# 512-column products in a mixer and two plain fp32 output units in a short convolution

## The edit

In the mixer, the units of all inputs but `k_g` and `q_g` now hold 512 rows of 512 columns. Two units of a pair, j = 0 and 1, are the two halves of the contraction: `half_piece` runs 4 x 3 matmuls with 512 columns for each, into one bank, and only after j = 1 is the bank read, by one 512-column copy or activation, or by two rotations. The order of the pieces, the place of the tree steps among them, the order in which the ring's slots are used and the points from which the three late raw slots may be filled change with it. In the short convolution the output units of groups 1 and 3 become plain: no split of the unit or of its part of h, and `project_plain` in the place of `project`.

```diff
-MIX = [("k_g", 0), ("q_g", 0), ("q_r", 0), ("q_r", 1), ("v_g", 0), ("k_r", 0), ("v_g", 1), ("k_r", 1),
-       ("r_g", 0), ("v_r", 0), ("r_g", 1), ("g_r", 0), ("g_r", 1), ("v_r", 1)]
+MIX = [("k_g", 0), ("q_g", 0), ("q_r", 0), ("q_r", 1), ("v_g", 0), ("v_g", 1), ("k_r", 0), ("k_r", 1),
+       ("r_g", 0), ("r_g", 1), ("v_r", 0), ("v_r", 1), ("g_r", 0), ("g_r", 1)]
+NARROW = ("k_g", "q_g")
+SC_PLAIN = (1, 3)
...
+RAW_ORDER = (2, 3, 0, 1, 6, 8, 4, 7, 5)
+HI_FIRST, HI_ORDER = (4, 2, 3, 0, 1), (4, 2, 3, 0, 5, 6, 1)
...
+    order = [("k_g", 0, c) for c in range(NC)] + [("q_g", 0)] + window("q_r")
+    for name, c in [("v_g", 0), ("v_g", 1), ("k_r", 0), ("v_g", 2), ("k_r", 1), ("v_g", 3), ("k_r", 2), ("k_r", 3)]:
+        order += chunk(name, c)
+    order += window("r_g") + chunk("v_r", 0) + window("g_r")
+    for c in range(1, NC):
+        order += chunk("v_r", c)
...
-    tree_at = order.index(("k_r", 0, 2))
-    for n in range(2 * NC):
-        after.setdefault(order[tree_at + n], []).insert(0, ("tree", n))
+    tree_at = order.index(("v_g", 1, 2))
+    for n, at in enumerate((0, 1, 2, 4, 5, 6, 8, 10)):
+        after.setdefault(order[tree_at + at], []).insert(0, ("tree", n))
...
-            elif n >= U_FFN[0] and slots is RAW_SLOT:
-                e.wait_ge(piece_done, len(pieces))
-            elif n >= U_FFN[0]:
+            elif slots is RAW_SLOT and slots[n] >= RING:
+                e.wait_ge(piece_done, len(pieces) if slots[n] == RING + 1 else first_half_used)
+            elif slots is HI_SLOT and n >= U_FFN[0]:
...
+            def half_piece(b, j, un, c0, n_rows):
+
+                wait_split(e, un)
+                if b >= PROJ and not j:
+                    e.wait_ge(piece_free[b % PROJ], b // PROJ)
+                wh, wl = parts(un, XK)
+                c = slice(c0 % XHALF, c0 % XHALF + n_rows)
+                for k in range(XK):
+                    kk = XK * j + k
+                    mm = products(ps[0:n_rows, b % PROJ, :], xp_hi[:, c0 // XHALF, kk, c], xp_lo[:, c0 // XHALF, kk, c], wh[:, k, :], wl[:, k, :],
+                                  kk == 0, kk == KD - 1)
+                mm.then_inc(piece_done, 1)
...
-                    e.wait_ge(h_ready, N_MIXOUT + h_splits(GROUP["sc"] + j - SC_LAG))
-                    project(un, h_hi, h_lo, 2 * (j - SC_LAG), KD, 2)
+                    g = GROUP["sc"] + j - SC_LAG
+                    if plain_group[g]:
+                        e.wait_ge(sem("h_whole"), g + 1)
+                        project_plain(un, 2 * (j - SC_LAG), KD)
+                    else:
+                        e.wait_ge(h_ready, N_MIXOUT + h_splits(g))
+                        project(un, h_hi, h_lo, 2 * (j - SC_LAG), KD, 2)
...
+                for i in range(2):
+                    link(rotate(kr_tok[:, c, 256 * i:256 * i + 256], piece_no[p], place[p], i, P, c))
...
-                split_to(un + (AHEAD if j < N_GROUPS - 1 else AHEAD - 2))
+                split_to(un + AHEAD - max(0, j + 3 - N_GROUPS))
...
-                parts_of_h(g, j)
+                if not plain_group[g]:
+                    parts_of_h(g, j)
```

More of the change, by code:

```diff
@@ L99, with sc_out_units @@
 PLAIN_GROUPS = (3, 6, 9, 10)
[L100 to L108, removed]
+SC_PLAIN = (1, 3)
+def sc_out_units():
+    at, out = U_SC, []
+    for j in range(N_GROUPS + SC_LAG):
+        at += 3 * (j < N_GROUPS)
+        if j >= SC_LAG:
+            out.append(at)
+            at += 1
+    return out
+PLAIN = {ffn_out_units(l)[i] for l in range(DEPTH) for i in PLAIN_GROUPS} | {sc_out_units()[j] for j in SC_PLAIN}
 def unit_before(slots, n):
@@ L118, in turn_of, with hi_slot @@
     return sum(slots[m] == slots[n] for m in slots if m <= n)
-RAW_SLOT = slots_of(RING, RING_LATE, 2, list(range(N_UNITS)))
-HI_SLOT = slots_of(HI, HI_LATE, HI, [n for n in range(N_UNITS) if n not in PLAIN])
+RAW_ORDER = (2, 3, 0, 1, 6, 8, 4, 7, 5)
+HI_FIRST, HI_ORDER = (4, 2, 3, 0, 1), (4, 2, 3, 0, 5, 6, 1)
+def hi_slot(m):
+    m -= N_MIX
+    return (m + N_MIX) % HI if m < 0 else HI_FIRST[m] if m < HI else HI_ORDER[(m - HI) % HI_LATE]
+RAW_SLOT = {n: n % RING if n < N_MIX else RAW_ORDER[(n - N_MIX) % RING_LATE] for n in range(N_UNITS)}
+HI_SLOT = {n: hi_slot(m) for m, n in enumerate(n for n in range(N_UNITS) if n not in PLAIN)}
 def splits_up_to(n):
@@ L223, in mix_steps, with chunk, window @@
 def mix_steps():
[L225 to L232, removed]
+    def chunk(name, c):
+        return [(name, 0, c), (name, 1, c)]
+    def window(name):
+        return [(name, 0), (name, 1)]
+    order = [("k_g", 0, c) for c in range(NC)] + [("q_g", 0)] + window("q_r")
[4 more added lines that the diff above has]
+        order += chunk("v_r", c)
     unit = {p: MIX.index(p[:2]) for p in order}
@@ L237, in mix_steps @@
         ("k_g", 0, 1): [("low_rank", 1), ("split", 3)],
[L238 to L246, removed]
+        ("k_g", 0, 2): [("gates",), ("split", 4), ("gates_pre",)],
@@ L247, in mix_steps @@
+        ("q_g", 0): [("split", 5)],
+        ("q_r", 0): [("split", 6), ("gates_ln",)],
+        ("q_r", 1): [("gates_sum",)],
+        ("v_g", 0, 0): [("turn_kq",), ("split", 8), ("tree_diff",)],
+        ("v_g", 1, 1): [("suffix",), ("prefix_keys",)],
+        ("k_r", 0, 0): [("tree_exp",)],
+        ("k_r", 1, 0): [("tree_mul", 0)],
+        ("k_r", 1, 1): [("turn_ret", "q_r")],
         ("r_g", 1): [("turn_ret", "k_r")],
-        ("v_r", 0, 1): [("turn_keys_g",), ("ret_scores",)],
+        ("v_r", 0, 0): [("turn_keys_g",), ("ret_scores",)],
@@ L249, in mix_steps @@
         ("g_r", 0): [("gla_out",)],
-        ("v_r", 0, 2): [("gla_norm",)],
-        ("g_r", 1): [("gla_inc",)],
-        ("v_r", 1, 0): [("turn_mix", 0)],
-    }
-    tree_at = order.index(("k_r", 0, 2))
-    for n in range(2 * NC):
-        after.setdefault(order[tree_at + n], []).insert(0, ("tree", n))
-    states_from = {"v_g": order.index(("k_r", 0, 1)), "v_r": order.index(("r_g", 1))}
+        ("v_r", 0, 1): [("gla_norm",)],
+        ("v_r", 1, 1): [("gla_inc",)],
+        ("v_r", 0, 2): [("turn_mix", 0)],
+    }
@@ L258, in mix_steps @@
+    tree_at = order.index(("v_g", 1, 2))
+    for n, at in enumerate((0, 1, 2, 4, 5, 6, 8, 10)):
+        after.setdefault(order[tree_at + at], []).insert(0, ("tree", n))
+    states_from = {"v_g": order.index(("v_g", 0, 2)), "v_r": order.index(("r_g", 1))}
     steps = [("low_rank", 0), ("split", 2)]
     tail = []
-    done = 7
+    done = 8
     for n, p in enumerate(order):
         steps.append(("pre" if p[0][0] in "kv" else "win",) + p + (unit[p],))
-        while tail and n >= states_from[tail[0][1]]:
+        while tail and n >= states_from[tail[0][1]] and n != len(order) - 2:
@@ L264, in mix_steps @@
             steps.append(tail.pop(0))
-        if p[0][0] == "v":
-            tail.append(("state",) + p)
+        if p[0][0] == "v" and p[1]:
+            tail += [("state", p[0], 0, p[2]), ("state", p[0], 1, p[2])]
         steps.extend(after.get(p, []))
-        if n < len(order) - 1 and end[done - HI] < n and first.get(done, len(order)) - n <= EARLY:
+        if n < len(order) - 1 and end[unit_before(HI_SLOT, done)] < n and first.get(done, len(order)) - n <= EARLY:
             done += 1
@@ L350, in build @@
         a_lr = sb("a_lr", [P, T])
-        v_tok = sb("v_tok", [P, 3, 256])
+        v_tok = sb("v_tok", [P, 2, 512])
         la_win, cum = sb("la_win", [P, GG, TP]), sb("cum", [P, GG, TP])
@@ L422, in build @@
         PROJ = 3
+        place, n_full = {}, 0
+        for p in pieces:
+            place[p] = n_full
+            n_full += p[1] in NARROW or p[2]
         STARTERS = 28
@@ L435, in build @@
         plain_group = [i in PLAIN_GROUPS for i in range(NQ)]
-        plain_group = plain_group + [False] * N_GROUPS + plain_group
+        plain_group = plain_group + [j in SC_PLAIN for j in range(N_GROUPS)] + plain_group
         def h_splits(g):
@@ L445, in wait_piece, with whole @@
         def wait_piece(e, *key):
-            n = next(m for p, m in piece_no.items() if p[:-1] == key)
+            n = next(m for p, m in place.items() if p[:-1] == key)
             e.wait_ge(piece_free[n % PROJ], n // PROJ + 1)
+        def whole(name, j):
+            return name in NARROW or j == 1
         def bank_free(e, g):
@@ L455, in bank_free @@
             elif NQ <= g < NQ + N_GROUPS:
-                e.wait_ge(h_ready, N_MIXOUT + h_splits(g))
+                e.wait_ge(sem("h_whole"), g + 1)
             else:
@@ L460, in bank_free @@
                 e.wait_ge(sem("last_made%d" % l), i + 1)
+        first_half_used = 1 + max(n for p, n in piece_no.items() if p[1] == "v_r" and p[3] < NC // 2)
         used = [None] * N_UNITS
@@ L584, in _ @@
             e.wait_ge(sem("gla_row_loaded"), 16)
-            for j in range(2):
-                wait_piece(e, "win", "r_g", j)
+            wait_piece(e, "win", "r_g", 1)
             e.tensor_tensor(z_r["r_g"][:, :, :], z_r["r_g"][:, :, :], bc(gla_g[:, :], 1, GH), ALU.mult).then_inc(sem("gla_gained"), 1)
```

(109 more changed lines are left out.)

## The computation

```python
z = x @ w_mix_in            # q_g, k_g, v_g, a_lr, r_g, q_r, k_r, v_r, g_r
log_a = log_sigmoid(a_lr @ w_gate_up + b_gate) / 16
o_g, s_gla = chunked_gated_linear_attention(q_g, k_g, v_g, log_a, s_gla)
o_r, s_ret = chunked_gated_linear_attention(rotary(q_r), rotary(k_r), v_r, log_gamma, s_ret)
y = concat(rms_head_norm(o_g) * silu(r_g), group_norm(o_r) * silu(g_r)) @ w_mix_out

gate_b, gate_c, h = split(x @ w_sc_in, 3)             # short convolution
conv, s_conv = causal_dwconv(gate_c * h, s_conv, w_dw, b_dw)
y = (gate_b * conv) @ w_sc_out

a, g = split(causal_dwconv(x @ w_ffn_in), 2)          # feed-forward, D_FF = 2816
y = (silu(g) * a) @ w_ffn_out
```

## The kernel as it stood

| | |
|---|---|
| Median of 3 runs | 433.54 us (432.51 to 433.93) |
| Profiled execution | 434.34 us, span of its slowest core 432.6 us |
| TensorE busy | 415.4 us (96%), 2472 matmuls |
| VectorE busy | 347.6 us (80%) |
| ScalarE busy | 268.5 us (62%) |
| DMA | 114.61 MB, mean 265 GB/s |
| Low part of a unit, VectorE, one | 2286 ns |
| Leading part of a unit, ScalarE, one | 1914 ns |
| Chain that ended last | TensorE 55%, VectorE 33%, DMA 5% |

### Its profile

One profiled execution on the slowest core, in us unless ns is written; L12 is line 12 of the kernel. 1 busy time (PEld: TensorE's weight loads), 2 busy tenths in 40 slices (PEclk: granted clock), 3 DMA queues, 4 the chain that ended last, 5 costly groups with the idle time before them and its releaser, 6 DMA issues.

```text
span 432.6 us, 6462 instructions; the slowest of 8 cores (429.4 to 432.6 us)
## 1 busy us (share of the span) xinstructions
PE 415.4 (96%) x2472; PEld 301.4 (70%) x2472; DVE 347.6 (80%) x630; ACT 268.5 (62%) x345; POOL 18.1 (4%) x36
## 2 busy tenths in 40 slices
PE   8899999999999999999999999999989999999993
PEld 8799998999999756666556554677645656556550
DVE  1557955886834668999999878899989999999955
ACT  2558522451435576998687855696726997687740
POOL 4000100000020001000000000000000000000000
PEclk9999999999999999999999999999989999999998
DMA  7999820231409999999999999999999999999600
GB/s 168 353 327 319 274 98 0 99 126 58 140 36 273 313 350 345 306 341 345 340 342 345 348 333 342 296 353 336 332 348 284 359 327 337 342 348 346 233 11 25
DMA packets 17712, 114.61 MB, mean 265 GB/s; under 512 B 2189, under 2 KB 2453, under 8 KB 5010
## 3 DMA queue, kind: packets, MB, share of 16 engines
q1 hardware_dynamic: 16306, 109.94, 76.3%
q0 software_dynamic: 1376, 4.26, 3.1%
HBM read 112.35 MB, written 1.84 MB: 264 GB/s over the span
## 4 chain that ended last, share of the span: by engine, by line
PE 55%; DVE 33%; DMA 5%; ACT 3%; issue 3%; SPq 0%; ACTq 0%; DVEq 0%
PE ps L622 14%; DVE w_lo L1229 14%; PE ps L624 13%; PE ps L623 13%; DVE late_lo L1229 7%; PE ps L854 6%; DMA w_raw<-w_units 5%; DVE u L1529 2%; DVE u L1525 1%; ACT w_hi L1005 1%; DVE x_tok L1499 1%; DVE xn L1495 1%; DVE h_lo L1546 1%; PE ps L939 1%; PE ps L723 1%
## 5 line engine op out<-in xcount | busy, mean ns | idle before, releaser
L1229 DVE TENSOR_TENSOR w_lo<-w_raw,w_hi 128x2048 fp32r<-128x2048 f32 x57 | 128.8, 2286 | 24.2 <-ACT w_hi L1005 24.1
L1005 ACT ACTIVATE w_hi<-w_raw 128x2048 fp32r<-128x2048 f32 x57 | 108.1, 1914 | 14.4 <-DMA w_raw<-w_units 14.3
L622 PE MATMUL ps<-w_hi,xp_hi 128*128 128x256 f32 (+1 forms) x280 | 81.8, 292 | 1.4 <-DVE w_lo L1244 1.0
L623 PE MATMUL ps<-w_hi,xp_lo 128*128 128x256 f32 (+1 forms) x280 | 79.0, 282 | 0.0
L624 PE MATMUL ps<-w_lo,xp_hi 128*128 128x256 f32 (+1 forms) x280 | 79.0, 282 | 0.0
L624 PE MATMUL ps<-w_lo,x_hi 128*72 128x512 f32 (+1 forms) x148 | 55.6, 375 | 0.0
L622 PE MATMUL ps<-w_hi,x_hi 128*72 128x512 f32 (+1 forms) x140 | 54.7, 391 | 0.0
L623 PE MATMUL ps<-w_hi,x_lo 128*72 128x512 f32 (+1 forms) x140 | 53.2, 380 | 0.0
L622 PEld LDWEIGHTS ps<-w_hi,xp_hi 128*128 128x128 f32 (+1 forms) x280 | 50.7, 181 | 3.4 <-DVE w_lo L1244 1.5
L623 PEld LDWEIGHTS ps<-w_hi,xp_lo 128*128 128x128 f32 (+1 forms) x280 | 50.8, 181 | 0.1
L624 PEld LDWEIGHTS ps<-w_lo,xp_hi 128*128 128x128 f32 (+1 forms) x280 | 50.8, 181 | 0.0
(11 more groups left out here) (260 smaller groups left out, 686.7 us busy)
## 6 DMA issues: line engine op xcount, KB each, us to landing
w_raw<-w_units SPq DMA_DIRECT2D x72, 1024.0 KB, 14.7
late_raw<-w_units SPq DMA_DIRECT2D x27, 1024.0 KB, 15.4
rows<-ln_rows POOLq DMA_DIRECT2D x8, 288.0 KB, 12.2
xp_raw<-x_slots SPq DMA_DIRECT2D x4, 512.0 KB, 10.9
w_raw<-w_units SPq DMA_DIRECT2D x2, 512.0 KB, 10.5
tabs<-tabs_in SPq DMA_DIRECT2D x1, 817.0 KB, 17.4
ret_new<-f_r POOLq DMA_DIRECT2D x1, 768.0 KB, 11.2
ss_r<-ret_in SPq DMA_DIRECT2D x1, 512.0 KB, 11.4
```

Source lines behind the costliest of these rows:

```text
L622: e.matmul(out, hi, wh, start=start, stop=False)
L623: e.matmul(out, lo, wh, start=False, stop=False)
L1005: e.activation(lead_of(n), raw(n), ACT.Copy).then_inc(hi_made, 1)
L1229: e.tensor_tensor(low(n), raw(n), lead_of(n).bitcast(F32), ALU.subtract).then_inc(lo_made, 1)
```

## Forecast, written ahead of the run

TensorE was taken to set the mixer's pace and VectorE to be the fuller engine in the short convolution; 2.6 + 0.5 + 1.2 = 4.3 us gained gave 429.3 us, between 425 and 434 us, with 0.75 for faster by over 0.3%.

## On the chip

Faster: a run takes 1.5% less time than it did.

The changed kernel takes 427.42 us (median of 4 runs, 426.87 to 427.82) against 433.74 us (4 runs, 432.51 to 434.94). The ratio is 0.9853, 95% interval 0.9830 to 0.9876, so it is faster by 6.3 us. Measured again later on another chip the ratio was 0.988 (0.9841 to 0.9918). The forecast was 429.3 us, a gain of 4.3 us.

What follows compares the result with a forecast made beforehand.

Steps and rivals of the forecast that it cites:

- The stream of the mixer: Mixer: TensorE sets the pace; 360 products of double width, each 0.239 - 0.232 us shorter, give 2.6 us less.
- The rival, tree steps held up by VectorE's bursts: Mixer: bursts of 512-column key rotations delay tree steps; three TensorE stalls of 2.29 us give 436 us; slower had 0.12.
- The short convolution: Short convolution: VectorE is fuller; two plain units save it 4.6 us, remove TensorE's 2.4 us wait, cost TensorE 1.6 us.
- The net: Short convolution: 2.4 us of waits saved plus part of 2.9 us idle, against 1.6 us more, leave about 1.2 us.
- The fetches: Mixer's end: fetching two or three units earlier lets weights lead more; half of TensorE's 1.0 us gap counted, 0.5 us.
- The other half of the step: Short convolution and on to 400 us: DMA engines are busy throughout, allowing the gain only as far as fetches lead.

## Looking back

### Why the prediction was right

**The stream of the mixer.** The prediction said that TensorE sets the mixer's pace and that 360 products of 512 columns are 2.6 us shorter than 720 of 256. This held. With everything else of the change kept and only the 256-column products put back, the kernel took 431.9 us in place of 427.4 us, and TensorE's stretch through the mixer, in the median of the eight cores, 117.12 us in place of 114.33: the width is worth 2.8 us. That the term came so near is partly luck: it rests on 0.007 us a product, a difference of two paces read from starts with two decimals, and leaves out that the shorter products make TensorE wait 0.7 us once for a tree step. The forecast had no term for the new order of pieces and tree steps with its fewer, wider copies. With the 256-column products it took the same stretch from 118.17 to 117.12 us, 1.05 us less, of which 0.7 us are two waits of TensorE, for the tree and for a split, that went away.

**The rival, tree steps held up by VectorE's bursts.** It came only in small: TensorE waited once for the tree, 0.44 us before and 0.74 us after, not three times 2.29 us.

**The short convolution.** The prediction said that VectorE holds TensorE there, that two plain units take the wait away and cost TensorE 1.6 us, and that 1.2 us stay. The mechanism was right: with the four units split again and the new mixer kept, the 2.1 us wait for h_lo was back on core 5, the stretch between the two layer norms took 55.76 us in the median and the kernel 430.8 us. The row it was read from did not show VectorE as the fuller engine: 43.98 us busy is less than TensorE's 44.08, and the 2.9 us in which TensorE was idle there already hold the 2.4 us of waits. The net was sized at half: the stretch went from 55.75 to 53.47 us, 2.3 us. The plain units cost less than forecast: start to start one takes 3.43 us in place of 2.81, so 1.2 us more for both; the forecast took the 3.60 us of the row, which include the end of the last product. And the last input pieces, which had taken 3.06 to 3.33 us before, take about 2.86 us each now, about 1 us less together. At one of them TensorE had waited 0.32 us for ScalarE's copy of u; what held the others is not shown.

**The fetches.** The prediction counted 0.5 us for the earlier fetch, as half of the 1.0 us in which TensorE was idle around the mixer's end. This step failed: that idle time did not shrink, TensorE is busy for 20.96 us of the 22 before and 20.97 after. What the earlier fetch does stands behind it. With the three late slots filled only at the mixer's end the kernel took 431.6 us, 2 to 4 us more, and the mixer ended within 0.5 us of the same time, but on five of eight cores the first feed-forward grew by 0.7 to 2.8 us. The early fetch adds nothing to an undisturbed core (103.76 us before and 103.78 after in the first feed-forward); it keeps the slowest core from waiting. The other half of the step, that the DMA engines allow the gain as far as the fetches lead, fits what was measured, though the row named for it ends at 322 us and not at 400. A mixer that ends 4 us earlier leaves 4 us less to fetch in, and the early fetch gives a lead of about three units at 145 us. With the plain units on the old mixer the kernel took 433.6 us, ratio 0.9986 (0.9957 to 1.0015), where 1.2 us had been forecast for them; the stretch of its median core was 1.1 us shorter.

The losers come in pairs. With the late fetch the cores 0 and 1, 2 and 3, 4 and 5, 6 and 7 of an execution differ by more than 3 us in span in 30 of 36 cases, and in 24 of 32 with the late fetch and split units; in the kernel before it is 10 of 148. Usually one core of a pair keeps its time and the other is late. This fits the Trainium skill, "HBM Reference", Specifications (TRN2): the two cores of a domain share its bandwidth, about 358 GB/s each when both stream. The traces show 339 GB/s with the DMA engines at 1.00 of their share on core 1 of the late kernel; that the late core loses bandwidth to its neighbour was not measured.

**The main cause** of the 6.3 us is TensorE's stream. On the median core it is 3.8 us shorter in the mixer, 2.8 us from the double width of the products and 1.05 us from the new order with its wider copies, and 2.3 us shorter in the short convolution, where VectorE no longer holds it. These are 6.1 us; another 0.3 us lie in the first 25 us, where the same product starts at 24.0 to 27.7 us by core and run. The slowest core gets all of it only with the early fetch: with the late one 3.0 us of the gain are left. The forecast time, 429.3 us, was near because a missing term of 1.05 us, a net of the plain units at half its size and a fetch term of another kind did not add up to more than 2 us.

### What to carry to other kernels

When the stream of one engine is made shorter, ask which fetch had its slack in that stream, and start it earlier by as much; else the slowest core gives part of the gain back. Of two parts that meet at the same limit, measure each alone and both: here the ratios were 0.992 with the wider products alone and 0.999 with the plain units alone, and 0.985, on another chip 0.988, together. Cut the trace of all cores at the stage borders: the medians tell which stage gained, and the outliers which resource is next. One core is not enough for a small term: on core 5 the new order seemed to be worth 0.25 us and on the median of eight cores 1.05 us, because of one wait of 0.6 us.

### What the runs showed of the hardware

The granted clock of TensorE fell on single cores after one short wait. On core 3 of the kernel before, TensorE waited 2.16 us for h_lo, and the next stretch ran at 0.57 of full speed (timeline of the products, then the busy time of the stretch with the clock, third from the end):

```profile
316.81 0.45 PE L622 MATMUL ps<-w_hi,h_hi 128*72 128x512 f32 x1 [2.16 <-DVE h_lo L1546]
...
318.31 0.63 PE L623 MATMUL ps<-w_hi,h_lo 128*72 128x512 f32 x1
318.74 0.63 PE L624 MATMUL ps<-late_lo,h_hi 128*72 128x512 f32 x1
```

```profile
314.00:317.00 3.00, 0.84 (x4) 0.34 (x3) 2.79 (x13) 1.60 (x1) 0.56 (x1) 1.00 0.98 347
317.00:321.00 4.00, 4.00 (x12) 2.21 (x12) 3.33 (x3) 0.31 (x1) 0.00 (x0) 0.57 1.05 358
```

The products start 0.43 us apart instead of 0.23, the lower level of 1.2 GHz, and the last twelve take 4.40 us (316.81 to 321.21) in place of 2.8. Core 5, with a wait of 2.15 us at the same place, kept its clock. At this place such a fall hit one core in the profiled execution of the kernel before, two with the mixer's part of the change alone and three with four split units and the late fetch. In those of the five kernels with two plain units there, whose TensorE does not wait, it hit none of 40 cores. As the time is that of the slowest core, it counts; why one core falls and its neighbour does not after the same wait is open. In the Trainium skill, "TensorE: Matmul & The Clock Gate", What's actually happening, the two levels are 1.2 and 2.4 GHz; the trace agrees, with granted clocks of 0.50 and 1.00 in the stretches without a change.

The second surprise is how small a fixed part a product has at this width. Start to start, 0.120 us for 256 columns and 0.231 us for 512 make 9 ns less for the double width, 3.2 us for 360 products. The Trainium skill, "TensorE: Matmul & The Clock Gate", Wait — 56ns, not 53.3ns?, gives N / 2.4 GHz + 2.5 ns at the full clock, an estimate of 109 and 216 ns by that page, 2.5 ns less for the double width; these fp32r products with a weight load before each take 11 and 15 ns more, and the measurement decides.
